# Retention heads of a hybrid decoder step: the sample group's state read on four 32-column tiles, and the rotary turn spread over the residual additions

### What is the reference?

```python
q = rotary(split_heads(q, RET_HEADS), pos)                       # x1*cos - x2*sin, x1*sin + x2*cos
k = rotary(split_heads(k, RET_HEADS), pos) * RET_QK_DIM ** -0.5
# per head, chunkwise: state r is 128 x 256
att = (q_ @ k_.T) * decay
o = att @ v_ + (q_ @ r) * inner
r = r * cdec + (k_ * kdec).T @ v_
# group norm over the 256 values of a head, times silu(gate), then @ w_out, added to x
```

### Which lines change?

The sample part of q goes into a zero-padded tile `rqs` (128 x 8 x 40, cleared once: per sequence 8 zeros, the 8 values, 24 zeros). The state read becomes eight matmuls with 32 columns of `rqs` as the stationary and the whole 128 x 256 state as the moving operand, on four column tiles: sequence b = 2j + r goes to output partitions 32j to 32j+31, its 8 tokens at row 8r, and the two sequences of a tile are accumulated. ACT copies the 128 x 256 result to `ot`. Two more matmuls with a 0/1 matrix `gather` (64 new columns of `every`) turn it and add it to the attention part. TensorE's k-steps between the small matmuls are shifted. On DVE the six operations of the two rotary turns go behind additions 0 to 5, one behind each.

```diff
+SPREAD = P // 4
+    b, t = np.divmod(np.arange(TS), LS)
+    spread = np.zeros((P, TS))
+    spread[SPREAD * (b // 2) + LS * (b % 2) + t, np.arange(TS)] = 1
+    every = np.concatenate([ident, ones, block, spread], axis=1)
...
+            e.wait(act, h, "ot")
+            o_act.done(nc.scalar.activation(ot[:, :], mx[:, 1, 0:RET_V], ACT.Copy), "ot")
...
-        def turn_phases(dve, h, out, a, b, name):
-            nc.vector.tensor_tensor(t1[:, :], a[:, :], co[:, 0, :], ALU.mult)
-            rotary.done(nc.vector.tensor_tensor(t2[:, :], b[:, :], co[:, 1, :], ALU.mult), "t" + name)
-            rotary.wait(dve, h, "t" + name)
-            rotary.done(nc.vector.tensor_tensor(out[:, :], t1[:, :], t2[:, :], ALU.add), "r" + name)
-            rotary.wait(dve, h, "r" + name)
+        def turn_step(dve, h, n):
+            out, a, b, name = ((rk, ka, kb, "k"), (rq, qa, qb, "q"))[n // 3]
+            if n % 3 == 0:
+                nc.vector.tensor_tensor(t1[:, :], a[:, :], co[:, 0, :], ALU.mult)
+            elif n % 3 == 1:
+                rotary.done(nc.vector.tensor_tensor(t2[:, :], b[:, :], co[:, 1, :], ALU.mult), "t" + name)
+            else:
+                rotary.wait(dve, h, "t" + name)
+                rotary.done(nc.vector.tensor_tensor(out[:, :], t1[:, :], t2[:, :], ALU.add), "r" + name)
+                rotary.wait(dve, h, "r" + name)
...
-            step(nc.vector.tensor_tensor(rqg[:, TP:T], rq[:, TP:T], ch[:, C_IN_S:C_IN_S + TS], ALU.mult), "qg")
+            step(nc.vector.tensor_tensor(rqs[:, :, LS:2 * LS], seqs(rq[:, TP:T]),
+                                         seqs(ch[:, C_IN_S:C_IN_S + TS]), ALU.mult), "qg")
...
             for m in range(KT):
-                if m in (0, 2) and not last:
-                    n = 4 + m // 2
-                    emptied(dve, phase, i, n)
-                    turn_phases(dve, h + 1, *((rk, ka, kb, "k"), (rq, qa, qb, "q"))[m // 2])
                 add_to_x(dve, phase, i, PLAIN[phase] + m, m)
+                if m < 6 and not last:
+                    if m % 3 == 0:
+                        emptied(dve, phase, i, 4 + m // 3)
+                    turn_step(dve, h + 1, m)
...
-            U(3, 2, 4)
+            U(3, 2, 3)
             pe.wait_ge(ret_in, 16 * (h + 1))
+            for r in range(2):
+                for j in range(4):
+                    b = 2 * j + r
+                    ins = mm(mx[j * SPREAD:(j + 1) * SPREAD, 1, 0:RET_V], rqs[:, b, LS - r * LS:LS - r * LS + SPREAD],
+                             r_s[:, b, :], r == 0, r == 1)
+            o_pe.done(ins, "ot")
+            U(3, 3, 5)
+            o_act.wait(pe, h, "ot")
             for d in range(2):
                 mm(mx[:, 0, d * TS:(d + 1) * TS], vtok[0:TS, NC, d * P:(d + 1) * P], att[0:TS, TP:T], True, False)
-                for b in range(NB):
-                    c = d * TS + b * LS
-                    ins = mm(mx[:, 0, c:c + LS], r_s[:, b, d * P:(d + 1) * P], rqg[:, TP + b * LS:TP + (b + 1) * LS],
-                             False, b == NB - 1)
+                ins = mm(mx[:, 0, d * TS:(d + 1) * TS], ot[:, d * P:(d + 1) * P], gather, False, True)
             o_pe.done(ins, "os")
-            U(3, 4, 6)
+            U(3, 5, 7)
             o_dve.wait(pe, h, "o_both")
             o_pe.done(sums(0, both), "mean")
-            U(3, 6, 8)
+            U(3, 7, 8)
             if not last:
-                U(4, 0, 6)
+                U(4, 0, 7)
             o_dve.wait(pe, h, "sq_both")
             o_pe.done(sums(2, both), "var")
             if not last:
-                U(4, 6, 8)
+                U(4, 7, 8)
```

More of the change, by code:

```diff
@@ L172, in constants @@
     block = padded(np.arange(TS)[:, None] // LS == np.arange(NB)[None, :])
-    every = np.concatenate([ident, ones, block], axis=1)
+    b, t = np.divmod(np.arange(TS), LS)
+    spread = np.zeros((P, TS))
+    spread[SPREAD * (b // 2) + LS * (b % 2) + t, np.arange(TS)] = 1
+    every = np.concatenate([ident, ones, block, spread], axis=1)
     tri, low = j <= i, j > i
@@ L218 @@
 E_POOL = ("df", "dtm", "b1", "b2", "kbg", "km", "b4", "b8", "qg", "b16", "b32", "b64", "um")
-O_PE = ("att", "tk", "tv0", "tv1", "kv", "op", "os", "mean", "var", "kvs")
-O_ACT = ("kdt", "v0", "v1", "osq", "oln", "oinv", "yh0", "yh1")
+O_PE = ("att", "tk", "tv0", "tv1", "kv", "op", "ot", "os", "mean", "var", "kvs")
+O_ACT = ("kdt", "v0", "v1", "ot", "osq", "oln", "oinv", "yh0", "yh1")
 O_DVE = ("qg", "att", "r0", "r1", "r2", "r3", "of_p", "of_s", "o_both", "cen", "sq_both",
@@ L250, in build @@
         w_lo = sb(ctx, "w_lo", [3, KT * P], F32R)
-        every = sb(ctx, "every", [2 * P + NB])
+        every = sb(ctx, "every", [2 * P + NB + TS])
         cols = sb(ctx, "cols", [ROWS_1 + ROWS_2])
@@ L256, in build @@
         ident, ones, block = every[:, 0:P], every[:, P:2 * P], every[:, 2 * P:2 * P + NB]
+        gather = every[:, 2 * P + NB:2 * P + NB + TS]
         acc = ctx.enter_context(nc.psum_tensor("acc", [P, 2, 2, 512], F32))
@@ L321, in build @@
             r_s = sb(m, "r_s", [NB, RET_V])
+            rqs = sb(m, "rqs", [NB, LS + SPREAD])
+            ot = sb(m, "ot", [RET_V])
             of = sb(m, "of", [2, T])
@@ L359, in build @@
         rotary = Steps(sem("odd_rotary"), ROTARY)
+        s_rqs = sem("rqs_zero")
         block_ = ctx.enter_context(nc.Block())
@@ L750, in odd_scalar @@
                 ahead(split_hi, act, phase, i, w + 2)
-        def turn_phases(dve, h, out, a, b, name):
-            nc.vector.tensor_tensor(t1[:, :], a[:, :], co[:, 0, :], ALU.mult)
-            rotary.done(nc.vector.tensor_tensor(t2[:, :], b[:, :], co[:, 1, :], ALU.mult), "t" + name)
-            rotary.wait(dve, h, "t" + name)
-            rotary.done(nc.vector.tensor_tensor(out[:, :], t1[:, :], t2[:, :], ALU.add), "r" + name)
-            rotary.wait(dve, h, "r" + name)
+        def turn_step(dve, h, n):
[8 more added lines that the diff above has]
+                rotary.wait(dve, h, "r" + name)
         def first_rotary(dve):
             dve.wait_ge(s_co, 16)
-            for n, (out, a, b, name) in enumerate(((rk, ka, kb, "k"), (rq, qa, qb, "q"))):
-                emptied(dve, "odd_kq", 0, n)
-                turn_phases(dve, 0, out, a, b, name)
+            nc.vector.memset(rqs[:, :, :], 0.0).then_inc(s_rqs, 1)
+            dve.wait_ge(s_rqs, 1)
+            for n in range(6):
+                if n % 3 == 0:
+                    emptied(dve, "odd_kq", 0, n // 3)
+                turn_step(dve, 0, n)
         def odd_vector(dve, phase, i, h, last=False):
```

### What does the profiler show before the change?

One profiled execution on the slowest core, in us unless ns is written; L12 is line 12 of the kernel. 1 busy time (PEld: TensorE's weight loads), 2 busy tenths in 40 slices (PEclk: granted clock), 3 DMA queues, 4 the chain that ended last, 5 costly groups with the idle time before them and its releaser, 6 DMA issues.

```text
span 1992.5 us, 34059 instructions
## 1 busy us (share of the span) xinstructions
PE 1882.4 (94%) x13527; PEld 1811.3 (91%) x13527; DVE 588.9 (30%) x872; ACT 614.7 (31%) x822; POOL 853.9 (43%) x1061
## 2 busy tenths in 40 slices
PE   6898999997999999998999999999997999999997
PEld 5897988886899999998999999999995999999996
DVE  3536363644311111003244244145234211111002
ACT  3625152433322222113333233233323322222122
POOL 2534444343544454447243343343333444444443
PEclk9999999998999999999999999999997999999998
DMA  5112121211122222323143143143141222222221
GB/s 142 43 33 75 42 75 34 73 43 44 57 84 84 79 79 82 88 78 117 43 117 107 43 122 101 42 122 102 41 134 56 63 76 82 84 84 79 81 86 55
DMA packets 254283, 153.19 MB, mean 77 GB/s; under 512 B 5136, under 2 KB 246549, under 8 KB 254240
## 3 DMA queue, kind: packets, MB, share of 16 engines
q1 hardware_dynamic: 239582, 139.81, 24.4%
q10 hardware_dynamic: 14658, 12.79, 2.0%
HBM read 138.23 MB, written 14.36 MB: 77 GB/s over the span
## 4 chain that ended last, share of the span: by engine, by line
PE 84%; DVE 7%; ACT 3%; issue 3%; POOL 1%; DMA 1%; ACTq 0%; DVEq 0%; SPq 0%; POOLq 0%
PE acc L448 62%; PE acc L468 8%; PE mx L1442 6%; PE mx L830 6%; PE mx L511 1%; DVE n_xf L570 1%; DVE ca L1215 1%; POOL w_lo L440 1%; PE mx L838 1%; DMA x_in<-in_x_sample 0%; DVE t L754 0%; ACT L519 0%; DVE t L755 0%; PE acc L1597 0%; DVE x L584 0%
## 5 line engine op out<-in xcount | busy, mean ns | idle before, releaser
L440 POOL TENSOR_TENSOR w_lo<-raw,w_hi 128x256 fp32r<-128x256 f32 x932 | 705.3, 788 | 1018.9 <-ACT w_hi L432 1018.9
L448 PE MATMUL acc<-xn_hi,w_hi 128*128 128x288 f32 x2224 | 499.3, 306 | 2.6 <-POOL w_lo L440 1.3
L448 PE MATMUL acc<-xn_hi,w_lo 128*128 128x288 f32 x2224 | 480.7, 298 | 0.0
L448 PE MATMUL acc<-xn_lo,w_hi 128*128 128x288 f32 x2224 | 479.1, 297 | 0.0
L432 ACT ACTIVATE w_hi<-raw 128x1024 fp32r<-128x1024 f32 (+1 forms) x237 | 246.7, 1042 | 536.7 <-PE acc L448 500.4
L448 PEld LDWEIGHTS acc<-xn_hi,w_hi 128*128 128x128 f32 x2224 | 361.4, 191 | 14.4 <-issue 6.9
L448 PEld LDWEIGHTS acc<-xn_hi,w_lo 128*128 128x128 f32 x2224 | 361.9, 191 | 0.0
L448 PEld LDWEIGHTS acc<-xn_lo,w_hi 128*128 128x128 f32 x2224 | 361.2, 190 | 0.0
L584 DVE TENSOR_TENSOR x<-acc,x 128x576 f32<-128x576 f32 (+1 forms) x112 | 84.2, 757 | 335.7 <-PE acc L448 333.9
L676 DVE TENSOR_TENSOR f_h<-acc,f_g 128x576 f32<-128x576 f32 x44 | 33.3, 758 | 444.6 <-PE acc L448 444.6
L448 PE MATMUL acc<-h_hi,w_hi 128*128 128x288 f32 x704 | 151.1, 296 | 0.0
(11 more groups left out here) (317 smaller groups left out, 2253.3 us busy)
## 6 DMA issues: line engine op xcount, KB each, us to landing
raw<-in_odd_w_in SPq DMA_DIRECT2D x48, 512.0 KB, 4.4
raw<-in_ffn_w_gate SPq DMA_DIRECT2D x44, 512.0 KB, 3.7
raw<-in_ffn_w_up SPq DMA_DIRECT2D x44, 512.0 KB, 3.7
raw<-in_ffn_w_down SPq DMA_DIRECT2D x32, 512.0 KB, 3.7
raw<-in_even_w_in SPq DMA_DIRECT2D x29, 512.0 KB, 3.9
r_s<-in_state_ret SPq DMA_DIRECT2D x8, 1024.0 KB, 6.3
raw<-in_odd_w_out SPq DMA_DIRECT2D x16, 512.0 KB, 3.7
out<-r_s ACTq DMA_DIRECT2D x8, 1024.0 KB, 5.7
```

The source lines that it names most:

```text
L440: ins = nc.gpsimd.tensor_tensor(w_lo[:, d, piece], raw[:, s, piece], w_hi[:, d, piece].bitcast(F32), ALU.subtract)
L448: ins = nc.tensor.matmul(out, w, mv[:, tokens], start=first and n == 0, stop=last and n == 2)
```

### How long did it take before?

| | us |
|---|---|
| median of 3 timed runs | 2005.63 |
| lowest, highest of them | 1999.49, 2006.86 |
| the profiled execution, its own time | 1994.9 |
| its span in the profile | 1992.5 |
| PE busy | 1882.4 (94%) |
| POOL, ACT, DVE busy | 853.9, 614.7, 588.9 |
| mean granted clock of TensorE over the span | 0.969 |

### What happened to the run time?

The edit saved 2.5% of the run time.

| us | before | changed |
|---|---|---|
| median of 4 timed runs | 2002.56 | 1951.49 |
| lowest, highest | 1998.0, 2006.86 | 1950.33, 1957.11 |
| the profiled execution, its own time | 1994.9 | 1950.33 |
| its span | 1992.5 | 1948.0 |
| mean granted clock over the span | 0.969 | 0.979 |

The ratio is 0.9751, interval 0.9718 to 0.9783: faster. Forecast were 1965.5, range 1948 to 1984. A second measurement gave 1953.33 and 0.9747 (0.9707 to 0.9788).

A forecast was written before the change was run, and what follows sets the result against it. TensorE was taken as the bound almost everywhere. Gains 15.2 + 16 + 9.7 less 0.9 make 40.0 us, taking the profiled 1994.9 to 1954.9; with 10.7 carried over, 1965.5 us, range 1948 to 1984.

The forecast's parts named there:

- TensorE is the bound: Whole kernel: TensorE has 84% of the chain; the change touches only the odd stage, eight heads of about 72 us.
- The 0.2 us taken for the larger constants: Ahead of x in the same queue: constants grow by 32 KB, guessed to cost 0.2 us.
- Part 1, the read: State read in each head: 2.6 instead of 4.49 us, saving 1.9 a head, 15.2 us in eight.
- the lower one that the prediction weighed: State read: the Trainium skill's 3.07 for four row tiles, about 1.3 us with entering and leaving, 1 us off the sum.
- the 0.1 at kvs: At kvs, one k-step behind var instead of two: 0.1 x 7 = 0.7 us cost.
- No wait for "ot": Behind the first read piece: two k-steps (1.59 us) cover ACT's copy, cost 0; without cover up to 0.7 us a head.
- Part 2, the clock: Behind the sample read in eight heads: clock falls go nearly all, 16 of 19.3 us gained.
- The argument from the idle-gap rule: Behind the reads: no idle time precedes the falls, so they stay and the sum lacks 16 us; chance 0.13.
- Part 3, the turn: Projection's wait for DVE's residual addition: stall of 1.99 us a head falls to 0.6, 1.39 x 7 = 9.7 us gained.
- The stall of 0.6 us a head: Projection: stall left because DVE's multiplications slow from 0.76 to 1.28 us while POOL splits weights.
- The carried-over 10.7 us: Whole kernel: the profiled execution lay 10.7 us below the timed median, 2005.63; added to 1954.9.
- its own likeliest case: Whole kernel: the forecast case, chance 0.48, spanning 1955 to 1973 us.

The follow-up runs named there:

- the run with 128 columns: Kernel before, each of the 16 state matmuls of a head moving 128 columns instead of 8 into a spare bank: 1982.19 us, ratio 0.9897.
- the turn alone: Kernel before with only the rotary turn spread, one operation behind each of additions 0 to 5: 1986.04 us, ratio 0.9898.
- the read alone: Changed kernel with the rotary turn put back as it was, so only the new state read remains: 1968.24 us, ratio 0.9806.

### Why was the prediction right?

- *TensorE is the bound, the change touches heads alone*: right; all but 0.1 of the 44.6 us lie between the first odd head and the last. The 0.2 us taken for the larger constants had no row behind it, and nothing of it shows: ahead of the heads no matmul starts more than 0.02 us later than in the kernel before.
- *Part 1, the read, 15.2 us*: the mechanism is right. The four tiles overlap nearly fully, 1.00 us against 1.2 taken, a factor of 3.6 where the lower one that the prediction weighed was 3.07; os 1.33 against 1.4. So 16.7 for the matmuls. Not in the sum was that the read is now two interruptions of the k-steps instead of one, 0.2 us a head; with the 0.1 at kvs, which was in it, the net is 14.3. That this is just what the sum has for both (15.2 less 0.9) is two misses that cancel, and luck. No wait for "ot", as said.
- *Part 2, the clock, 16 of 19.3*: right in its mechanism for the falls behind the reads, which the run with 128 columns showed; the size was 18.4, since no fall was left from head to head. The argument from the idle-gap rule of the Trainium skill's page "TensorE: Matmul & The Clock Gate", section "Why this matters for your kernels", would have given 0 for the falls behind the reads; the rows and that run decide against it there: the engine was busy all the time in front of each of them. But the prediction says that no idle time stood in front of any fall, and read the third and the fifth head wrongly in that: two of the falls, some 3 us together, came right behind the idle time at the fifth tile. It counted them all the same under the read, and they went, too: with the turn alone, which takes the stall away, and with the read alone, where the stall is 0.2 us shorter.
- *Part 3, the turn, 9.7 us*: 11.9. The stall of 0.6 us a head that was taken for the contention with POOL was not there; no wait for the additions is left, where about 4 us were forecast at tiles 6 to 8. The contention was (1.29 and 1.18 instead of 0.75), but only two operations a head met it, one each in POOL's two pieces. That the half us of freedom took them up fits the missing wait, and was not tried.
- *The carried-over 10.7 us* was the largest miss. Of the 14.0 us between forecast and median, 4.6 are the 40.0 against 44.6, and 9.4 are that the changed kernel's profiled execution lies about at its own median. The timed runs of the kernel before that were measured beside the experiments have clocks of 0.956 to 0.967, where its profiled one has 0.969. So that execution was a lucky one for the clock, and its distance to the median did not belong to the changed kernel, whose runs have 0.974 to 0.979. That the luck lay in the falls behind the reads is likely (they were 3.4 us long in six heads here, 6.8 in seven with the turn alone), and not shown. This was written as the reason for the range's lower end and should have been in the forecast. (1954.9 and 10.7 also make 1965.6, not 1965.5.)
- *How near it was*: 1951.5 is inside the range, 3.5 us above its lower end, but below the 1955 to 1973 that the prediction gave to its own likeliest case. The terms were right or up to 2.4 us low, one by one; the place in the range was decided by the distance between one execution and the median.

### What carries over to other kernels?

Here a matmul with 128 x 128 stationary and 8 moving columns cost as much as one that moves 128 (reads of 4.42 and 4.52 us), and 4.4 us of them in a head cost another 1.6 us or more in the clock behind them. So look at the granted clock behind each burst of small matmuls, not only at its length. Where many small stationaries meet a large operand, try making the large one the moving operand (this kept the clock) and putting the small ones on column tiles (this saved the time); keep neighbouring small matmuls at the same number of rows, by padding with zeros if need be. Where one execution is profiled, compare its clock with that of the timed runs before carrying its distance to the median over.

### What did the runs show of the hardware?

- Four 32-column tiles, plain fp32, 256 columns each: 8 matmuls in 1.00 or 1.02 us by their order, against 3.60 one after the other, with a 64-column stationary.
- A low clock behind matmuls with 8 columns (in all eight heads before, 3.4 or 6.8 us; in seven of eight, 10.2 us, with the read split in two), and none behind the same loads with 128 columns. 1.8 us of such matmuls in the changed kernel brought it in one head of eight.
- A low clock of 3.4 us right behind an idle time of about 1.8 us in two of seven cases before and one of seven with 128 columns.
- A change between 64-row and 128-row matmuls: about 0.13 us.
- DVE's operations on two SBUF tiles took 1.1 to 1.3 us instead of 0.75 beside POOL's; its additions with a PSUM operand stayed at 0.74 to 0.76 beside them.
